# Eight modulation blocks a unit, output weights loaded in pairs, and the halo tile's last output products moved behind the first tile's rows

## The chip, the cores and the metric

The kernel runs on the 8 cores of one Trainium2 chip. Each core computes one 128-row tile of the output and shares nothing with the others during the run. The time is device microseconds of the slowest core. Engines: PE multiplies matrices, DVE and ACT work on vectors, POOL is GpSimd, SP issues the DMAs.

## What is computed

Two layers over x (1024 rows, 1024 columns), with shift, scale and gate made from a vector c (adaLN "modulation"). Layer A is causal differential attention with 8 heads, layer B sliding-window attention that reads a shared K/V:

```python
shift, scale, gate = ada_modulation(c, a_ada_w[l], a_ada_b[l], 3)   # silu(c) @ w + b
u = rms_norm(h, a_norm_g[l]) * (1 + scale) + shift
q, k, v, z = jnp.split(u @ a_w_in[l], 4, axis=-1)
q, k = rms_norm(q, ...), rms_norm(k, ...)                # per head, before the scores
a = softmax(q1 k1 - slopes*dist) - lam * softmax(q2 k2 - slopes*dist)
o = rms_norm(a @ v, a_subln_g[l]) * (1.0 - lambda_init) * silu(z)
h = h + gate * (o @ a_w_out[l])                          # end of layer A
ukv = rms_norm(h, kv_norm_g) * (1 + kv_scale) + kv_shift # shared K/V for layer B
u   = rms_norm(h, b_norm_g[l]) * (1 + scale) + shift
q, z = jnp.split(u @ b_w_in[l], 2, axis=-1)
h = h + gate * (window_attention(q, k_s, v_s) * silu(z)) @ b_w_out[l]
```

## The kernel before

**Tiles.** A core needs layer A's output for two tiles of 128 rows: its own (t = 0, "first tile") and the one before it, which layer B's window reaches into (t = 1, "halo tile"). Keys and values are projected for all 8 tiles.

**Units.** `project(u, i)` for u = 0 to 7 gives head u's q, k, v and z of row tile i. Each unit has 8 weight chunks of 128 x 512 (chunk number k = 8u + c). While PE projects unit u, it does the attention of head h = u - 1 between the projections. Units 8 and 9 are the output weights (chunks 64 to 79), 10 and up are layer B's and are loaded in pairs (`load_wb`). A matrix product at full precision is made of three (`three`): a chunk is loaded into one of 4 buffers `raw`, ACT makes the high half (`split_high`, w_hi, L930), and DVE for odd chunks or POOL for even ones the low half (`split_low`, w_lo, L380), in a ring of 11.

**Order.** Every engine's order is written by hand, and every wait is on a semaphore. SP issues all DMAs, in its one order, so a load that waits holds back all loads behind it. `load_w(k)` waits until the low half of chunk k - 4 is made (`w_low`), since it takes its buffer.

**Modulation.** 48 later blocks of adaLN weights (512 KB each) are loaded into the two halves of `adabuf` and each reduced by one instruction of DVE (`later_modulation(u, i)`, L1314). `load_ada` of block k waits on `ada_done`, until block k - 2 is reduced. Unit 1 has 7 blocks, as every unit up to the sixth has, and the seventh has the last 6.

**Start of a unit.** DVE ends a unit with `keys_low(2u)` and `split_low(k + 11)`, which is chunk 3 of the next unit. The next unit starts with `scores(h, 0, 0)` and `project(u, 0)` (8 chunks of three 512-wide matmuls), and then `turn_keys(2h + 1)` (L592), which needs the normed keys of tiles 4 to 7 (`group_norm`, st, L1357). For these ACT copies out tile 7, squares (L955), and takes roots (L960, L962), and DVE sums (L1340).

**End of layer A.** After the last projection PE does head 7's attention between the products with the output weights: `out_a(t, half, heads)`. `turn_out(h)` transposes a head's output `ob` (L629). Head 7's products come last, for (0, 0), (0, 1), (1, 0), (1, 1), each raising `y_mm`. Then DVE multiplies by the gate (`gated`, L1609), adds x (`residual`, L1614), ACT squares the row (`row_squares`, L1179), DVE and ACT make the normed row `h_hat`, and PE turns it (`turn_rows`, L792). `keep_clock` are matmuls without use between them. `project_b` (L801) starts layer B.

The two lines on which SP's order hangs:

```python
sp.wait_ge(ada_done, k - 1)                                  # load_ada, block k
w_ready(sp, k - 2 * RAW if is_early(k - RAW) else k - RAW)   # load_w, chunk k
```

Of the kernel before, what the change touches and what calls it, by code (L numbers as in the profile page):

```python
# [41 lines left out]
U_OUT_A, U_BQ, U_BZ, U_OUT_B = 8, 10, 12, 14  # L42
ADA0 = 2 * KD
ADA_UNIT = 7
# [42 lines left out]
def flat(t):  # L87
    return t.rearrange("p a n -> p (a n)")

# [11 lines left out]
def build(nc, x_rows, par, par_rows, dist_a, dist_b, ada_w, w_all, w_b, w_kv, out):  # L101
    ctx = ExitStack()
    with ctx:
# [94 lines left out]
        gtab = late("gtab", [P, 2, D])  # L198
        h1 = late("h1", [P, 2, D])
        bias_b = late("bias_b", [P, B_HEADS, 2 * P])  # L200
        wkv = late("wkv", [P, KD, 2 * P])
        ub = late("ub", [P, KD, P])
# [134 lines left out]
        def raw_chunk(k):  # L337
            return (raw_early if is_early(k) else raw)[:, k % RAW, :]
# [47 lines left out]
        def _(sp):  # L386
# [25 lines left out]
            def load_ada(u, i):  # L412
                k = ADA_UNIT * (u - 1) + i
# [32 lines left out]
            for u in range(1, A_HEADS + 1):  # L446
# [3 lines left out]
                if u == 1:  # L450

                    load_ada(1, 2)
                    load_ada(1, 3)
                    load_w(k + 4)
                    load_ada(1, 4)
                    load_w(k + 5)
                    load_ada(1, 5)
                    load_ada(1, 6)
# [3 lines left out]
                elif u < A_HEADS:  # L462
# [5 lines left out]
                else:  # L468

                    sp.wait_ge(proj, A_HEADS * NT)  # L470
                    sp.dma_start(xr[:, :, :], x_rows[0:2 * P, :].rearrange("(t p) n -> p t n", p=P)).then_inc(xr_loaded, 16)
                    sp.wait_ge(weighed, 2 * A_HEADS - 2)
                    sp.dma_start(dist2[:, :], dist_b).then_inc(dist2_loaded, 16)
                    load_w(k + 4)
                    sp.dma_start(wkv[:, :, :], w_kv).then_inc(wkv_loaded, 16)
                for c in range(7 if u == 1 else 5, 8):
                    load_w(k + c)
            for m in range(4 * (UNITS - U_BQ)):
                load_wb(m)
# [6 lines left out]
        def _(pool):  # L486
# [49 lines left out]

            pool.wait_ge(dist2_loaded, 16)
            for j, head in enumerate(B_ORDER):
                if j % 4 == 0:
                    split_low(pool, 8 * (A_HEADS + 1) + j // 2)  # L540
# [8 lines left out]
        def _(pe):  # L549
# [268 lines left out]
            turn_rows(1)  # L818
            project_b(1, U_BQ + 1, ub, bq_mm)
# [106 lines left out]
        def _(act):  # L926
# [327 lines left out]
            row_squares(1)  # L1254
# [46 lines left out]
        def _(dve):  # L1301
# [27 lines left out]
            def later_modulation(u, i):  # L1329
                k = ADA_UNIT * (u - 1) + i  # L1330
# [489 lines left out]
```

## Time and profile before

| | us |
|---|---|
| median of 3 runs | 471.14 (470.58 to 473.06) |
| the profiled execution | 472.5 |
| its span, slowest core (core 4) | 470.7 |
| spans of the eight cores | 464.4 to 470.7 |
| PE busy | 440.1 (93%) |
| DVE busy | 342.7 (73%) |
| ACT busy | 254.7 (54%) |
| POOL busy | 90.1 (19%) |

Times in the profile are microseconds from the span's start, on core 4. A row of the timeline is start, duration, engine and line, operation, out<-in, count, and in brackets how long the engine had stood idle before it and which instruction released it. "Granted clock" is TensorE's, as a share of 2.4 GHz: 0.50 is the 1.2 GHz level.

### The profile page before, as it was taken

Reading aid. Unit: us, or ns where it says so; the run is one execution under the profiler, and the core shown is the slowest. Engines: PE = TensorE matmul, PEld = TensorE weight load, DVE = VectorE, ACT = ScalarE, POOL = GpSimd, SP = SyncE. Lnnn points to the kernel's source line nnn. Section 1 sums busy time; section 2 is a strip of 40 time slices with the busy share of each in tenths; the row PEclk is TensorE's granted clock in tenths of the full one; section 3 lists DMA queues with packets and bytes.
Section 4 is the critical chain, followed back from the end, with each engine's and each line's share of the span. In section 5 each row is a group of like instructions: output and inputs, shape, how many; then the busy total and the mean of one; then the engine's idle time right before and its main releaser. Section 6 shows DMA issues by size and latency. Waiting matters only on the chain.

```text
span 470.7 us, 7699 instructions; the slowest of 8 cores (464.4 to 470.7 us)
## 1 busy us (share of the span) xinstructions
PE 440.1 (93%) x2768; PEld 376.4 (80%) x2768; DVE 342.7 (73%) x731; ACT 254.7 (54%) x596; POOL 90.1 (19%) x86
## 2 busy tenths in 40 slices
PE   5899899979999999899999999999997799999996
PEld 4787788879899799689979979988996587474762
DVE  2599978898897888779788789888955727233542
ACT  5776666645465475446646555564664535423740
POOL 0000044043023104202401320330240820000110
PEclk9999999998999999989999999999999999999999
DMA  8999961544535553542464354165126519991001
GB/s 227 320 325 325 302 177 45 167 171 133 145 104 156 163 173 103 150 151 91 158 186 151 131 153 157 61 224 170 47 69 212 185 44 301 316 362 45 0 1 45
DMA packets 28198, 75.86 MB, mean 161 GB/s; under 512 B 3072, under 2 KB 3328, under 8 KB 27904
## 3 DMA queue, kind: packets, MB, share of 16 engines
q1 hardware_dynamic: 28160, 75.37, 50.9%
q8 instruction: 22, 0.36, 0.3%
q14 instruction: 16, 0.13, 0.1%
HBM read 74.84 MB, written 0.52 MB: 160 GB/s over the span
## 4 chain that ended last, share of the span: by engine, by line
PE 62%; DVE 21%; ACT 7%; DMA 6%; issue 3%; SPq 0%; DVEq 0%; ACTq 0%
PE ps L553 10%; PE ps L555 10%; PE ps L554 10%; PE ps L801 9%; PE ps L621 5%; DVE w_lo L380 5%; DMA raw<-w_all 4%; PE ps L612 3%; DVE ada L1314 3%; PE ps L604 2%; PE ps L605 2%; DMA x_row<-x_rows 2%; PE ps L672 2%; DVE u_lo L374 2%; PE ps L873 2%
## 5 line engine op out<-in xcount | busy, mean ns | idle before, releaser
L553 PE MATMUL ps<-w_hi,u_hi 128*128 128x256 f32 (+1 forms) x512 | 163.8, 320 | 5.4 <-DVE u_lo L374 3.2
L555 PE MATMUL ps<-w_hi,u_lo 128*128 128x256 f32 (+1 forms) x512 | 159.4, 311 | 0.0
L554 PE MATMUL ps<-w_lo,u_hi 128*128 128x256 f32 (+1 forms) x512 | 159.4, 311 | 0.0
L553 PEld LDWEIGHTS ps<-w_hi,u_hi 128*128 128x128 f32 x512 | 98.1, 192 | 14.3 <-DVE w_lo L380 4.4
L554 PEld LDWEIGHTS ps<-w_lo,u_hi 128*128 128x128 f32 x512 | 98.3, 192 | 5.2
L555 PEld LDWEIGHTS ps<-w_hi,u_lo 128*128 128x128 f32 x512 | 98.1, 192 | 5.4
L1314 DVE CUSTOM_DVE_ANT_0 adabuf<-adabuf,c_silu,prm 128x1024 f32<-128x1024 f32 x52 | 81.8, 1577 | 0.0
L380 POOL TENSOR_TENSOR w_lo<-raw,w_hi 128x512 fp32r<-128x512 f32 x35 | 49.4, 1413 | 79.7 <-ACT w_hi L930 68.7
L930 ACT ACTIVATE w_hi<-raw 128x512 fp32r<-128x512 f32 x76 | 46.2, 625 | 21.5 <-DMA raw<-w_all 21.4
L982 ACT ACTIVATE e<-e,negm 128x1024 f32<-128x1024 f32 (+1 forms) x31 | 33.8, 1094 | 32.7 <-DVE negm L1384 32.7
L380 DVE TENSOR_TENSOR w_lo<-raw,w_hi 128x512 fp32r<-128x512 f32 x41 | 38.3, 937 | 4.7 <-ACT w_hi L930 4.5
L948 ACT ACTIVATE st<-ps 128x256 f32<-128x256 f32 x64 | 24.2, 387 | 30.6 <-PE ps L555 30.4
L621 PE MATMUL ps<-st,aT 128*128 128x128 f32 x240 | 29.9, 278 | 0.0
L621 PEld LDWEIGHTS ps<-st,aT 128*128 128x128 f32 x240 | 28.8, 195 | 0.3 <-ACT aT L989 0.2
L604 PE MATMUL ps<-kk,qst 128*128 128x512 f32 (+1 forms) x64 | 26.3, 410 | 2.8 <-issue 2.3
L1384 DVE CUSTOM_DVE_ANT_0 e<-ps,bias,negm 128x512 f32<-128x512 f32 x31 | 22.1, 748 | 5.9 <-PE ps L605 5.8
L605 PE MATMUL ps<-kk,qst 128*128 128x512 f32 (+1 forms) x64 | 24.8, 388 | 0.0
L1384 DVE CUSTOM_DVE_ANT_0 e<-ps,bias 128x512 f32<-128x512 f32 (+1 forms) x31 | 18.7, 624 | 5.0 <-PE ps L605 3.6
L1368 DVE TENSOR_TENSOR kk<-ps,kk 64x512 fp32r<-64x512 f32 x16 | 10.9, 684 | 15.3 <-ACT kk L975 15.2
L612 PE MATMUL ps<-ident,e 128*128 128x128 f32 x120 | 15.8, 273 | 6.0 <-DVE e L1401 6.0
L1401 DVE SCALAR_TENSOR_TENSOR e<-e,ratio 128x1024 f32<-128x1024 f32 (+1 forms) x15 | 19.2, 1281 | 0.5
L504 POOL TENSOR_SCALAR ez<-ez 128x256 f32<-128x256 f32 x8 | 3.2, 399 | 84.0 <-ACT st L948 84.0
(205 smaller groups left out, 703.6 us busy)
## 6 DMA issues: line engine op xcount, KB each, us to landing
adabuf<-ada_w SPq DMA_DIRECT2D x52, 512.0 KB, 3.9
raw<-w_all SPq DMA_DIRECT2D x76, 256.0 KB, 3.5
ada<-ada_w SPq DMA_DIRECT2D x12, 512.0 KB, 13.2
wb_ring<-w_b SPq DMA_DIRECT2D x12, 512.0 KB, 13.3
x_row<-x_rows SPq DMA_DIRECT2D x8, 512.0 KB, 9.7
raw<-w_b SPq DMA_DIRECT2D x4, 512.0 KB, 8.5
wb_u<-w_b SPq DMA_DIRECT2D x4, 512.0 KB, 9.8
wb_late<-w_b SPq DMA_DIRECT2D x4, 512.0 KB, 10.1
```

The lines of the kernel that those rows point to most:

```text
L380: eng.tensor_tensor(w_lo[:, w_slot(k), :], raw_chunk(k), w_hi[:, w_slot(k), :].bitcast(F32), ALU.subtract).then_inc(w_low[k % 2], 1)
L553: pe.matmul(o, s_hi, w_hi[:, s, t], start=start, stop=False)
L554: pe.matmul(o, s_hi, w_lo[:, s, t], start=False, stop=False)
L555: return pe.matmul(o, s_lo, w_hi[:, s, t], start=False, stop=stop)
L604: pe.matmul(o, qst[:, 0, 2 * t + s, :], kk[:, s, lo:hi], start=True, stop=False)
L605: mm = pe.matmul(o, qst[:, 1, 2 * t + s, :], kk[:, s, lo:hi], start=False, stop=True)
L621: mm = pe.matmul(ps[:, B_OUT, t * P:(t + 1) * P], aT[:, j * P:(j + 1) * P], st[:, V0 + NT * (h % 2) + j, :], start=(j == t), stop=(j == NT ...
L801: mm = pe.matmul(ps[:, bank, :], rows[:, c, :], wb_chunk(n), start=(c == 0), stop=(c == KD - 1))
L930: act.activation(w_hi[:, w_slot(k), :], raw_chunk(k), ACT.Copy).then_inc(w_high[k % 2], 1)
L982: act.activation(e, e, ACT.Exp, scale=-1.0, bias=negm[:, t, s:s + 1], accum_out=lsum[:, t, s:s + 1]).then_inc(exped, 1)
L1314: dve.tensor_tensor_reduce(weights, weights, c_silu[:, :], 1.0, prm[:, C_ADAB + j:C_ADAB + j + 1], ALU.mult, ALU.add, mod[:, j:j + 1]).the ...
L1384: dve.tensor_tensor_reduce(e, ps[:, B_SCORE + s, lo - FW * c:hi - FW * c], bias[:, t, lo:hi], -1.0, negm[:, t, 2 + s:3 + s] if c else HUGE ...
```

## The change

Four things:

1. The modulation blocks are dealt out anew: 2 in unit 1, 8 in each of units 2 to 6, 6 in unit 7. The eighth, `later_modulation(u, 7)`, stands behind `split_low(k + 11)` at the unit's end.
2. SP's order in units 2 to 6: block (u, 7) is loaded behind chunk 4 of the next unit, block (u + 1, 0) behind that, then chunk 5, block (u + 1, 1), and chunks 6 and 7. In unit 1 only two blocks stand among the chunks.
3. The last eight output chunks (72 to 79) are loaded as four pairs into `raw_out`, over the space of `u_hi`, which is free once the projections are done. Four `split_low` of POOL come ahead of all sixteen `bias_b` instead of among them, and ACT does `keys_high` one split sooner.
4. Of head 7's products only those of the first tile come ahead of its rows. Those of the halo tile, `out_a(1, half, (7,))`, come behind `turn_rows(0)`; the gate's transposes all come ahead of `turn_out(7)`, and `out_a(1, 1, 2..6)` behind it in two parts. DVE gates the halo tile only behind `ub`, and ACT does `kv_rows(0)` ahead of `row_squares(1)`. `keep_clock` goes from 14 and 4 to 8 and none.

```diff
-ADA_UNIT = 7
+ADA_FIRST = 2
+ADA_UNIT = 8
+def ada_block(u, i):
+    return i if u == 1 else ADA_FIRST + ADA_UNIT * (u - 2) + i
...
-            for u in range(1, A_HEADS + 1):
+            for u in range(1, A_HEADS):
...
-                    for i in range(2, ADA_UNIT):
+                    for i in range(2, ADA_UNIT - 1):
                         load_ada(u, i)
                     load_w(k + 4)
-                    for i in range(2):
-                        load_ada(u + 1, i)
+                    load_ada(u, ADA_UNIT - 1)
+                    if u + 1 < A_HEADS:
+                        load_ada(u + 1, 0)
+                    load_w(k + 5)
+                    if u + 1 < A_HEADS:
+                        load_ada(u + 1, 1)
...
+            sp.wait_ge(proj, A_HEADS * NT)
+            for m in range(KD // 2):
+                k = OUT_PAIRED + 2 * m
+                arrived(sp, OUT_PAIRED - RAW + m)
+                sp.dma_start(raw_out[:, 2 * m:2 * m + 2, :], w_all[k:k + 2].rearrange("c p n -> p c n")).then_inc(w_loaded[m], 16)
...
             weigh(h, 1)
-            out_a(1, 1, range(2, h))
-
             pe.wait_ge(gate_cols, 1)
-            gate_as_rows(range(0, 4))
+            gate_as_rows(range(KD)).then_inc(gate_rows, 1)
             turn_out(h)
-            gate_as_rows(range(4, KD)).then_inc(gate_rows, 1)
+            out_a(1, 1, range(2, 4))
             pe.wait_ge(o_split, A_HEADS)
-            for t in range(2):
-                for half in range(2):
-                    out_a(t, half, (h,)).then_inc(y_mm, 1)
+            for half in range(2):
+                out_a(0, half, (h,)).then_inc(y_mm, 1)
+            out_a(1, 1, range(4, h))
...
-            keep_clock(3, 14)
+            keep_clock(3, 8)
             turn_rows(0)
-            keep_clock(3, 4)
-
-            pe.wait_ge(y_gated, 4)
+            for half in range(2):
+                out_a(1, half, (h,)).then_inc(y_mm, 1)
+
+            pe.wait_ge(y_gated, 2)
...
-            for j in range(8, 11):
+            for j in range(8, 10):
                 split_high(k + j)
             keys_high(2 * h + 1)
+            split_high(k + 10)
...
+            act.wait_ge(ub_mod, 1)
+            kv_rows(0, range(KD))
+            row_squares(1)
             row_seeds(1)
...
                 split_low(dve, k + 11)
+                later_modulation(u, 7)
...
             residual(0)
-            gated(1)
             row_variance(0)
...
             last.then_inc(ub_mod, 1)
+            gated(1)
+            residual(1)
```

How SP's list reads in unit 6, before, with the waits of each load (`adabuf` is a modulation block, `raw` a weight chunk):

```order
88 L420 DMA adabuf<-ada_w 128x1024 [waits ada_done] x5
89 L393 DMA raw<-w_all 128x512 [waits w_low_even]
90 L420 DMA adabuf<-ada_w 128x1024 [waits ada_done] x2
91 L393 DMA raw<-w_all 128x512 [waits w_low_odd]
92 L393 DMA raw<-w_all 128x512 [waits w_low_even]
93 L393 DMA raw<-w_all 128x512 [waits w_low_odd]
```

And in the changed kernel:

```order
89 L433 DMA adabuf<-ada_w 128x1024 [waits ada_done] x5
90 L406 DMA raw<-w_all 128x512 [waits w_low_even]
91 L433 DMA adabuf<-ada_w 128x1024 [waits ada_done] x2
92 L406 DMA raw<-w_all 128x512 [waits w_low_odd]
93 L433 DMA adabuf<-ada_w 128x1024 [waits ada_done]
94 L406 DMA raw<-w_all 128x512 [waits w_low_even]
95 L406 DMA raw<-w_all 128x512 [waits w_low_odd]
```

A third block's load now stands ahead of the last two chunks (c = 6 and 7).

DVE at the same place, from the last keys of a unit to the first scores of the next, before:

```order
L1368 TENSOR_TENSOR kk<-ps,kk 64x512
L1369 TENSOR_TENSOR kk<-ps,kk 64x512
L380 TENSOR_TENSOR w_lo<-raw,w_hi 128x512
L1384 ISA e,negm<-ps,bias 128x512
L1384 ISA negm 128x1
```

And in the changed kernel, units 2 to 6:

```order
L1386 TENSOR_TENSOR kk<-ps,kk 64x512
L1387 TENSOR_TENSOR kk<-ps,kk 64x512
L393 TENSOR_TENSOR w_lo<-raw,w_hi 128x512
L1332 ISA adabuf,mod<-adabuf,c_silu,prm 128x1024
L1332 ISA mod 128x1
L1402 ISA e,negm<-ps,bias 128x512
```

The modulation block has come in behind the low half of the chunk.

PE at the end of layer A, from the last `weigh` to layer B, before (`gcol` is the gate, `ob` head 7's output, `ident` alone is keep_clock, `h_hat` a normed row):

```order
L621 MATMUL ps<-st,aT 128x128 x7
...
L737 MATMUL ps<-ident,gcol 128x128 x4
L629 MATMUL ps<-ident,ob 128x128 x2
L737 MATMUL ps<-ident,gcol 128x128 x4
...
L649 MATMUL ps<-ident 128x128 x14
L792 MATMUL ps<-ident,h_hat 128x128 x8
L649 MATMUL ps<-ident 128x128 x4
L801 MATMUL ps<-raw,ub 128x512 x4
```

And in the changed kernel:

```order
L638 MATMUL ps<-st,aT 128x128 x7
L754 MATMUL ps<-ident,gcol 128x128 x8
L646 MATMUL ps<-ident,ob 128x128 x2
...
L666 MATMUL ps<-ident 128x128 x8
L807 MATMUL ps<-ident,h_hat 128x128 x8
L570 MATMUL ps<-w_hi,oT_hi 128x512
L571 MATMUL ps<-w_lo,oT_hi 128x512
L572 MATMUL ps<-w_hi,oT_lo 128x512
...
L816 MATMUL ps<-raw,ub 128x512 x4
```

The five products (15 rows) that stood between `weigh` and the gate's transposes are behind `ob`, and two products have gone from ahead of `h_hat` to behind it.

## Rows read from the trace of the kernel before

**Rows 1.** The page, busy time of PE: us, share of the span, instructions.

```profile
PE 440.1 (93%) x2768; PEld 376.4 (80%) x2768; DVE 342.7 (73%) x731; ACT 254.7 (54%) x596; POOL 90.1 (19%) x86
```

**Rows 2.** Timeline, PE, where it had stood at the starts of three units.

```profile
198.37 0.50 PE L553 MATMUL ps<-w_hi,u_hi 128*128 128x512 f32 x1 [2.00 <-DVE w_lo L380]
...
318.41 0.66 PE L592 MATMUL ps<-ident,st 128*128 128x128 f32 x4 [0.22 <-DVE st L1357]
...
357.21 0.66 PE L592 MATMUL ps<-ident,st 128*128 128x128 f32 x4 [0.21 <-DVE st L1357]
```

**Rows 3.** Timeline from 311 to 318, ACT, then DVE, then POOL.

```profile
312.04 1.25 ACT L930 ACTIVATE w_hi<-raw 128x512 fp32r<-128x512 f32 x2 [1.15 <-DMA raw<-w_all]
313.32 0.39 ACT L948 ACTIVATE st<-ps 128x256 f32<-128x256 f32 x1
313.74 0.63 ACT L955 ACTIVATE sq<-st 128x512 f32<-128x512 f32 x1
315.80 0.63 ACT L930 ACTIVATE w_hi<-raw 128x512 fp32r<-128x512 f32 x1 [1.43 <-DMA raw<-w_all]
...
311.18 1.63 DVE L380 TENSOR_TENSOR w_lo<-raw,w_hi 128x512 fp32r<-128x512 f32 x1
...
316.46 0.69 DVE L380 TENSOR_TENSOR w_lo<-raw,w_hi 128x512 fp32r<-128x512 f32 x1 [0.43 <-ACT w_hi L930]
...
317.66 0.69 DVE L1357 TENSOR_TENSOR st<-st,n_rs 128x512 f32<-128x512 f32 x1
...
313.37 1.30 POOL L380 TENSOR_TENSOR w_lo<-raw,w_hi 128x512 fp32r<-128x512 f32 x1 [1.12 <-ACT w_hi L930]
```

**Rows 4.** Timeline of SP's queue, the weight loads at the same place.

```profile
307.31 10.20 SPq L393 DMA_DIRECT2D raw<-w_all  x7
```

**Rows 5.** DMA view: loads, count, KB each, median us from issue to landing.

```profile
adabuf<-ada_w SPq DMA_DIRECT2D x52, 512.0 KB, 3.9
raw<-w_all SPq DMA_DIRECT2D x76, 256.0 KB, 3.5
...
xr<-x_rows SPq DMA_DIRECT2D x1, 1024.0 KB, 7.5
wkv<-w_kv SPq DMA_DIRECT2D x1, 1024.0 KB, 5.9
```

**Rows 6.** Windows: busy us of PE, PEld, DVE, ACT, POOL; granted clock, DMA, GB/s.

```profile
184.00:187.00 3.00, 3.00 (x28) 3.00 (x27) 1.42 (x3) 1.93 (x7) 0.00 (x0) 1.00 1.01 322
...
199.00:202.00 3.00, 2.81 (x11) 2.23 (x10) 1.77 (x4) 2.13 (x7) 0.00 (x0) 0.52 0.27 89
...
363.00:366.00 3.00, 2.87 (x7) 2.32 (x8) 1.99 (x6) 0.00 (x0) 1.68 (x2) 0.50 0.05 19
```

**Rows 7.** Timeline of the second unit: PE, DVE twice, POOL.

```profile
105.68 0.98 PE L612 MATMUL ps<-ident,e 128*128 128x128 f32 x7 [3.08 <-DVE e L1401]
...
101.26 1.28 DVE L1314 CUSTOM_DVE_ANT_0 adabuf<-adabuf,c_silu,prm 128x1024 f32<-128x1024 f32 x1
...
102.98 1.32 DVE L1394 SCALAR_TENSOR_TENSOR l0e<-lsum 128x1 f32<-128x1 f32 x1
...
101.43 2.87 POOL L500 TENSOR_SCALAR bias<-bias 128x2048 f32<-128x2048 f32 x1 [4.49 <-DVE negm L1384]
```

**Rows 8.** Timeline, end of layer A: ACT, PE, DVE.

```profile
360.42 0.57 ACT L974 ACTIVATE kk<-ps 64x512 fp32r<-64x512 f32 x1
...
363.13 0.76 PE L604 MATMUL ps<-kk,qst 128*128 128x512 f32 x1 [2.31 <-issue]
...
374.42 1.09 PE L612 MATMUL ps<-ident,e 128*128 128x128 f32 x8 [2.90 <-DVE e L1401]
...
386.88 0.38 PE L629 MATMUL ps<-ident,ob 128*128 128x128 f32 x2
...
389.42 1.32 DVE L1609 TENSOR_TENSOR h<-ps,gtab 128x512 f32<-128x512 f32 x2 [1.14 <-PE ps L555]
...
397.51 2.81 PE L801 MATMUL ps<-raw,ub 128*128 128x512 f32 x6 [0.24 <-issue]
```

More of the change, by code:

```diff
@@ L198, in build @@
         gtab = late("gtab", [P, 2, D])
+        raw_out = over(late_at[0] - 4 * KB, "raw_out", [P, KD, FW])
         h1 = late("h1", [P, 2, D])
+        ub = late("ub", [P, KD, P])
         bias_b = late("bias_b", [P, B_HEADS, 2 * P])
         wkv = late("wkv", [P, KD, 2 * P])
-        ub = late("ub", [P, KD, P])
         wb_u = late("wb_u", [P, 4, FW])
@@ L461, in _ @@
                         load_ada(2, i)
-                elif u < A_HEADS:
-                    for i in range(2, ADA_UNIT):
+                else:
+                    for i in range(2, ADA_UNIT - 1):
                         load_ada(u, i)
                     load_w(k + 4)
-                    for i in range(2):
-                        load_ada(u + 1, i)
[L468 to L476, printed above, removed]
-                    load_w(k + c)
-            for m in range(4 * (UNITS - U_BQ)):
+                    load_ada(u, ADA_UNIT - 1)
[4 more added lines that the diff above has]
+                        load_ada(u + 1, 1)
+                for c in range(7 if u == 1 else 6, 8):
+                    load_w(k + c)
+            sp.wait_ge(proj, A_HEADS * NT)
[3 more added lines that the diff above has]
+                sp.dma_start(raw_out[:, 2 * m:2 * m + 2, :], w_all[k:k + 2].rearrange("c p n -> p c n")).then_inc(w_loaded[m], 16)
+            sp.dma_start(xr[:, :, :], x_rows[0:2 * P, :].rearrange("(t p) n -> p t n", p=P)).then_inc(xr_loaded, 16)
+            sp.wait_ge(weighed, 2 * A_HEADS - 2)
+            sp.dma_start(dist2[:, :], dist_b).then_inc(dist2_loaded, 16)
+            for m in range(2):
+                load_wb(m)
+            sp.dma_start(wkv[:, :, :], w_kv).then_inc(wkv_loaded, 16)
+            for m in range(2, 4 * (UNITS - U_BQ)):
                 load_wb(m)
@@ L534, in _ @@
                     split_low(pool, last)
+            for k in range(OUT_PAIRED, OUT_PAIRED + KD, 2):
+                split_low(pool, k)
             pool.wait_ge(dist2_loaded, 16)
             for j, head in enumerate(B_ORDER):
-                if j % 4 == 0:
-                    split_low(pool, 8 * (A_HEADS + 1) + j // 2)
                 last = pool.tensor_scalar(bias_b[:, j, :], dist2[:, :], slope_b(head), 1.0, ALU.mult, ALU.mult)
@@ L1253, in _ @@
             row_normed(0)
-            row_squares(1)
             act.wait_ge(h_turned, 2)
@@ L1509, in _ @@
                 masked_max(0, 0, 0, s)
-            later_modulation(1, 2)
+            later_modulation(1, 0)
             for s in range(2):
                 masked_max(0, 0, 1, s)
-            later_modulation(1, 3)
+            later_modulation(1, 1)
             split_low(dve, 17)
@@ L1518, in _ @@
             group_sums(2)
-            later_modulation(1, 4)
             group_norm(2)
@@ L1522, in _ @@
                 masked_max(0, 1, 1, s)
-            later_modulation(1, 5)
             combine(0, 1)
             queries_low(1)
-            later_modulation(1, 6)
             keys_low(2)
@@ L1632, in _ @@
             residual(0)
-            gated(1)
             row_variance(0)
             row_roots(0)
-            residual(1)
             dve.wait_ge(h_turned, 1)
```

24 lines of the change are left out of this document (11 added, 13 removed).

## The prediction

> **What bounds the kernel now.** I read the page first: PE is busy 440.1 of 470.7 us [rows 1], so what counts is where PE stands still, and what stands late there. The chain of waits and the timeline show the same pattern at the start of each attention unit from the third (u = 2) on. PE turns the second half of the keys at L592, and in six of the seven cases it had to wait about 0.2 us for DVE's normed keys (st, L1357) [rows 2]. (In one of the six, before 199.58, it had stood 2.00 us for the last weight chunk just before.) Two of these seven starts are shown; all seven are at 119.28, 158.52, 199.58, 239.81, 279.31, 318.41 and 357.21, so a unit lasts 38.8 to 41.1 us. PE has no slack at this point, and DVE only just makes it. Going back from 318.41 [rows 3]: st at 317.66 came behind the low half of the last weight chunk (316.46), that behind ACT's high half (315.80), and that behind the chunk's DMA, on which ACT had waited 1.43 us. SP issued this DMA when DVE had finished split_low(k+11), at 311.18 + 1.63 = 312.8. So the path from one turn of keys to the next runs through SP's queue.
>
> Two other places have standstills of their own. In the second unit (u = 1) PE waits 3.08 us for combine(0,1) [rows 7]. At the end of layer A it waits 2.31 us until 363.13 and 2.90 us until 374.42 [rows 8].
>
> **1. Eight modulation blocks a unit: the load that SP is stuck behind.** From u = 2 to 6 DVE now takes an eighth block, later_modulation(u, 7), behind split_low(k+11), and SP's list has the load of block (u+1, 1) ahead of the last two weight chunks of the next unit, c = 6 and c = 7. The two blocks share a buffer, so this load waits until block (u, 7) is reduced. SP issues in order, so c = 6 and 7 wait too, though chunk 6 needs nothing that late: before, the seven weight loads from 307.31 ran through on their own waits, and c = 6 was in w_hi with the pair of splits at 312.04 [rows 3, 4].
>
> Worked out on the boundary at 318.41. split_low ends at 312.8, the block takes 1.28 [rows 7], so SP comes free at T = 314.2. From T, 512 KB of adaLN weights, then 256 KB and 256 KB must come in. A busy stretch moved 322 GB/s [rows 6], which is 1.6 us for 512 KB and 0.8 for each chunk. A 256 KB load alone takes 3.5 us to land and one of 512 KB 3.9 by the median [rows 5]. A fixed part of 1.9 to 2.4 and 322 GB/s give chunk 6 at T + 4.3 to 4.8, that is 318.5 to 319.0, and chunk 7 at 319.4 to 319.9. The nearest rows for 1 MB as one load are 5.9 (wkv) and 7.5 (xr) [rows 5], so the upper end for chunk 7 is 321.7. The lower end is that the three loads overlap fully, chunk 6 at T + 2.8.
>
> Now the chain behind chunk 6, with ACT's order: w_hi 0.63, copy_out 0.39, squares 0.63 [rows 3], done at about 320.3 for a landing at 318.6. DVE's sums 0.67 and variance 0.17 follow, to 321.1, ACT's two roots to 321.6, the Newton steps to 322.3, st 0.69, and PE turns keys at 323.1 instead of 318.41: +4.7. PE itself stands from the end of chunk 5 (316.3) until POOL's 1.30 us split of chunk 6 is done at 320.6, and again for chunk 7 until 321.8. Both ways end at the same time within 0.2 us. With the later landing it is +5.2; I take +4.8.
>
> To this comes the clock. After the 2.31 us standstill before 363.13 the granted clock was 0.50 in 363 to 366, that is the 1.2 GHz level, with matmuls 0.43 us apart instead of 0.23 [rows 6, 8]; after a 2.00 us standstill before 198.37 it was 0.52 in 199 to 202 [rows 2, 6]. Three us at half rate lose 1.5 us of work. Here part of it lies under PE's second wait, so I take 0.7 a boundary, and 0 and 1.6 as its ends.
>
> Five boundaries (u = 2 to 6): 5 x (4.8 + 0.7) = 27.5 us. The one at 199.58 was already late (DMA 4.9 us instead of 2.7, clock 0.52, unit 41.06 long); a longer stall covers some 2 us of that. Sum of this part **+25.5**, with ends from 5 x 3.0 - 2 = +13 to 5 x 7.2 = +36.
>
> The Trainium skill, page "DMA: Bandwidth & Descriptors", section "Anatomy of one DMA — SWDGE (gpsimd) path", fits a DMA as 2.0 us plus bytes over 436 GB/s; an estimate by it is 4.4 us for the 1 MB instead of my 5.2 to 5.7, and 4 to 6 us less over the five boundaries, so some 485.5 in all. This case's rows are slower than the fit for every size that they show (3.5, 3.9, 5.9), so the sum stays with them.
>
> **2. Two blocks instead of seven in the second unit.** Five blocks of 1.28 us leave DVE, 6.4 us. Hardly any of it was on the path. Block 4 ends at 98.17, but ACT's roots for the same norm end at 98.06, so DVE would have waited. Block 5, at 101.26, lies beside ACT's exps, after which DVE went on at 102.90 [rows 7]. What is on the path is the contention: POOL's bias halving took 2.87 us beside this block, against 1.9 in later units, and held DVE's L1394 for 1.32 us instead of 0.14. Without the block POOL ends about 0.9 us sooner: **-0.9**, ends 0 and -4.7 (all of the 3.08 us and the slow stretch behind it).
>
> **3. Output weights in pairs, keys_high ahead of split_high(k+10).** Before, ACT was held by the loads of chunks 73 and 74 and did keys_high only at 360.42; DVE finished the keys at 363.0 and PE stood until 363.13 [rows 8]. Now the pairs need only the end of the projections (about 350.3) and SP, which is free at 352; the first lands near 356.3, ACT splits 72 and 73 by 357.5 and does keys_high when PE's turn is over at 357.9. The keys are ready at 360.6, before PE gets there (360.8). The 2.31 us go, and so does the slow stretch, 1.5 us. PE's next wait, for combine(7,0) until 374.42, shrinks little, since DVE comes forward by the same amount. The contention of POOL there (L1394 1.15 us) goes in part, 0.4. The 16 bias tables of POOL (1.80 us for four at best) now come all behind the four splits and end near 382; their reader is at 430, so that is covered. **-4.2**, ends -2.5 (the clock drops at the next 2.9 us standstill instead) and -5.5.
>
> **4. Late output products behind the first tile's rows.** After weigh(7,1) PE had 3.4 us of products (out_a(1,1,2..6)) before turn_out; ob was ready at 385.4 but PE turned it at 386.88 [rows 8]. Now eight small transposes stand there, and PE turns at about 385.6: -1.3. gated(0), which began at 389.42 [rows 8], begins at 388.1 and the halo tile's gating no longer stands between residual(0) and the roots. turn_rows(0) comes at about 394.0 instead of 395.29. Behind it stand two products of 0.69 us, and ub is ready at 395.9 rather than 397.4, since residual(1) no longer stands ahead of it. project_b begins at about 396.5 instead of 397.51 [rows 8]: **-1.0**. Row 1 is next: ACT's kv_rows(0), 2.9 us, now stand ahead of row_squares(1), and h_hat of the halo tile is ready near 402.9, with PE due at 403.4. That is 0.5 us of cover; if it is gone the gain is gone: ends 0 and -1.5. The layer behind is PE's, and stays.
>
> **Sum.** The profiled execution took 472.5 us, 470.7 of it the span. 472.5 + 25.5 - 0.9 - 4.2 - 1.0 = 491.9. It was 1.4 over the median of the three runs (471.1), so I forecast **490.5**.
>
> **Rivals.** (a) *Loads overlap.* The three transfers behind T hardly delay one another, chunk 6 lands at T + 2.8 and the chain from there gives +3.0 a boundary: 15 - 2 - 6 = +7, **478**. For it: a chunk's 256 KB take 3.5 us by the median, nearly what 512 KB take. Against it: stretches with several loads run at 322 GB/s and no faster. 15%. (b) *Slow clock and slow transfers.* Every stall brings the whole 1.6 us of the half rate and transfers take as long as xr's 7.5: +36 - 5 less 1.4, **502**. For it: both standstills of 2.0 and 2.3 us were followed by it. Against it: the one of 2.90 before 374.42 was not. 14%. (c) *The boundary is hidden, and the change is faster*: **465**, from -0.9 - 4.2 - 1.0 alone. The mechanism is SP's queue at the same place: if chunk 7 still came in by 315.8, PE would not see the block. That needs 1 MB within 1.6 us after T. I know no row for it; it would happen only if block (u, 7) were reduced some 4 us earlier than I read, which decides it, since anything later costs PE directly. 6%. (d) *Nothing to measure*: three of the five boundaries hidden by luck in arrival, within 0.5% (about what a measurement of this kernel can tell from no change). 3%.
>
> **Chances.** 62% for the forecast with its own range of 483 to 498, 15%, 14%, 6% and 3% for the rivals. Faster by over 0.5%: 0.06, within: 0.03, slower: 0.91. The range of 8 in 10 runs from 478 to 502.
>
> **What would show it.** In the profile after: PE waits of some 4 us at chunk 6 in units 3 to 7 (POOL's w_lo) and about a further us at chunk 7; units 44 us long from turn to turn, but the last one (into layer A's end, no eighth block) still 39; SP's load of block (u+1, 1) waiting on DVE's modulation and both chunks landing 4 to 6 us behind it; PE's clock dipping once a unit; no wait at the scores near the old 363; and the span from the last turn of keys to project_b about 5 us shorter. The forecast is wrong if units stay at 39 us, or if the dips are absent and the stalls under 3 us.

## The result, and the profile after

| us | before | after |
|---|---|---|
| median of the runs | 471.0 | **497.0** |
| lowest to highest | 470.6 to 473.1 | 496.7 to 497.5 |
| profiled execution | 472.5 | 496.7 |
| its cores' spans | 464.4 to 470.7 | 486.4 to 494.8 |
| mean of its cores' spans | 467.2 | 489.9 |
| their granted clock | 0.987 to 1.000 | 0.972 to 0.979 |

The ratio is 1.054, with a 95% interval of 1.051 to 1.058: 5.4% slower. The forecast was 490.5, in a range of 478 to 502. In some executions the cores of one die show a lower granted clock and the time is longer; these are left out of all times, means and ratios here, which leaves a single run of experiment 7, while two of the four runs of experiment 3 still have two such cores (0.93 to 0.94).

The slowest core of the profiled execution is core 3 now (before: core 4). The page, busy time of the engines and the costliest group, beside [rows 1]:

```profile
PE 446.0 (90%) x2748; PEld 378.8 (77%) x2748; DVE 338.6 (68%) x731; ACT 254.7 (51%) x596; POOL 86.6 (17%) x86
...
L570 PE MATMUL ps<-w_hi,u_hi 128*128 128x256 f32 (+1 forms) x512 | 167.0, 326 | 22.2 <-POOL w_lo L393 17.2
```

The waits view of core 3: engine, line and the releaser, then us in total, how often, the longest (the last row is SP's queue).

```profile
PE ps L570 <- POOL w_lo L393: 17.2, 5, 3.6
PE ps L629 <- DVE e L1419: 3.9, 2, 2.1
...
SPq L433 <- DVE mod L1332: 126.0, 39, 6.4
```

The first row is new. Five times, once at each boundary from u = 2 to 6, PE stands for POOL's low half of a weight chunk. PE is also busy 5.9 us more than in [rows 1] although it does 20 fewer matmuls, so it ran at the lower clock for longer.

One boundary from all sides, timeline of core 3 from 334 to 346: SP's queue, then DVE, ACT, POOL and PE. The columns are start, us, engine and line, operation, and in brackets how long the engine had stood and for whom. It answers to [rows 3] and [rows 4].

```profile
336.90 0.33 SPq L433 DMA_DIRECT2D adabuf<-ada_w  x1
337.27 7.53 SPq L406 DMA_DIRECT2D raw<-w_all  x6
...
334.03 1.64 DVE L393 TENSOR_TENSOR w_lo<-raw,w_hi 128x512 fp32r<-128x512 f32 x1
335.59 1.27 DVE L1332 CUSTOM_DVE_ANT_0 adabuf<-adabuf,c_silu,prm 128x1024 f32<-128x1024 f32 x1
...
342.96 0.69 DVE L1358 TENSOR_REDUCE n_ssum<-sq 128x8 f32<-128x512 f32 x1 [4.14 <-ACT sq L972]
...
344.97 0.69 DVE L1375 TENSOR_TENSOR st<-st,n_rs 128x512 f32<-128x512 f32 x1
...
341.23 0.63 ACT L947 ACTIVATE w_hi<-raw 128x512 fp32r<-128x512 f32 x1 [6.24 <-DMA raw<-w_all]
341.88 0.38 ACT L965 ACTIVATE st<-ps 128x256 f32<-128x256 f32 x1
342.30 0.63 ACT L972 ACTIVATE sq<-st 128x512 f32<-128x512 f32 x1
342.83 0.61 ACT L947 ACTIVATE w_hi<-raw 128x512 fp32r<-128x512 f32 x1
...
341.93 1.27 POOL L393 TENSOR_TENSOR w_lo<-raw,w_hi 128x512 fp32r<-128x512 f32 x1 [6.81 <-ACT w_hi L947]
...
339.44 0.40 PE L572 MATMUL ps<-w_hi,u_lo 128*128 128x512 f32 x1
343.25 0.50 PE L570 MATMUL ps<-w_hi,u_hi 128*128 128x512 f32 x1 [3.41 <-POOL w_lo L393]
...
344.50 0.79 PE L570 MATMUL ps<-w_hi,u_hi 128*128 128x512 f32 x1 [0.21 <-DVE w_lo L393]
...
345.94 1.05 PE L609 MATMUL ps<-ident,st 128*128 128x128 f32 x4
```

Read it from the top. DVE ends block (u, 7) at 336.86 and SP issues the load of block (u+1, 1) at 336.90, at the same moment. The weight loads of chunks 6 and 7 follow at 337.27, and behind them, in the same row, the next unit's first four. Chunk 6 is in at 341.23, which is 4.3 us behind SP's release, ACT had stood 6.24 us for it, POOL splits it, and PE, which had ended chunk 5 at 339.84, starts again at 343.25 after 3.41 us.

The windows view of core 3, busy us of PE, PEld, DVE, ACT, POOL, then granted clock, DMA share, GB/s, in the stall, behind it, and behind an earlier one:

```profile
340.00:343.00 3.00, 0.00 (x0) 0.00 (x0) 0.04 (x1) 1.72 (x4) 1.07 (x1) 1.00 0.85 313
343.00:346.00 3.00, 2.53 (x7) 1.55 (x8) 2.86 (x8) 0.86 (x3) 0.20 (x1) 0.67 0.38 108
346.00:349.00 3.00, 3.00 (x15) 2.72 (x14) 1.58 (x4) 2.52 (x7) 0.00 (x0) 0.76 0.55 186
...
166.00:169.00 3.00, 3.00 (x12) 2.46 (x11) 1.67 (x3) 1.97 (x6) 0.00 (x0) 0.50 0.31 102
```

From 340 to 343 the queues moved 313 GB/s. That is more than the block and chunks 6 and 7: between 337 and 343 five loads came in, 1.57 MB, with two chunks of the next unit behind them. Chunk 7, issued at 337.7, landed 4.1 us later, 4.9 behind SP's release. After each stall the granted clock fell to the lower of the two levels. Behind the first one PE's 512-wide matmuls stand 0.42 us apart instead of 0.23:

```profile
165.93 0.63 PE L571 MATMUL ps<-w_lo,u_hi 128*128 128x512 f32 x1
166.35 0.63 PE L572 MATMUL ps<-w_hi,u_lo 128*128 128x512 f32 x1
```

The second unit and the end of layer A, rows of PE, DVE, SP and ACT on core 3 in order of what they show, which answer to [rows 7] and [rows 8]:

```profile
109.73 0.98 PE L629 MATMUL ps<-ident,e 128*128 128x128 f32 x7 [2.12 <-DVE e L1419]
...
108.00 0.36 DVE L1412 SCALAR_TENSOR_TENSOR l0e<-lsum 128x1 f32<-128x1 f32 x1
...
380.47 3.88 SPq L487 DMA_DIRECT2D raw_out<-w_all  x4
...
383.98 0.63 ACT L947 ACTIVATE w_hi<-raw 128x512 fp32r<-128x512 f32 x1 [1.08 <-DMA raw<-w_all]
...
386.60 0.66 PE L609 MATMUL ps<-ident,st 128*128 128x128 f32 x4 [1.47 <-DVE st L1375]
...
390.35 0.47 PE L621 MATMUL ps<-kk,qst 128*128 128x512 f32 x1
...
421.90 2.31 PE L816 MATMUL ps<-raw,ub 128*128 128x512 f32 x5
```

The wait for combine(0,1) shrank from 3.08 to 2.12 us, as DVE's instruction in front of it no longer takes 1.32 us but 0.36. The wait at the scores near the old 363 is gone. From the last turn of keys (386.60) to project_b (421.90) it is 35.3 us. But the last turn of keys itself now waits 1.47 us, behind the last output chunk that is loaded singly (chunk 71, 383.98), whose low half DVE makes just ahead of the normed keys. SP issued that load at 380.0 and the four paired loads from 380.47, and the window shows the queues full:

```profile
384.00:387.00 3.00, 1.53 (x9) 0.98 (x9) 2.25 (x8) 1.34 (x4) 0.00 (x0) 1.00 0.97 337
```

The DMA view, median us from issue to landing, beside [rows 5]:

```profile
adabuf<-ada_w SPq DMA_DIRECT2D x52, 512.0 KB, 3.6
raw<-w_all SPq DMA_DIRECT2D x68, 256.0 KB, 3.9
...
raw_out<-w_all SPq DMA_DIRECT2D x4, 512.0 KB, 6.8
```

### The profile page after: what moved, and what is told of

It is laid out like the page before. It is cut to its first block, busy times and chain, and to the rows that moved or that the text cites. A ratio compares the mean times of both kernels' runs of the same rounds, so it can differ in the third digit from the quotient of the medians.

```text
span 494.8 us, 7656 instructions; the slowest of 8 cores (486.4 to 494.8 us)
## 1 busy us (share of the span) xinstructions
PE 446.0 (90%) x2748; PEld 378.8 (77%) x2748; DVE 338.6 (68%) x731; ACT 254.7 (51%) x596; POOL 86.6 (17%) x86
## 4 chain that ended last, share of the span: by engine, by line
PE 59%; DVE 20%; DMA 8%; ACT 7%; issue 4%; SPq 1%; POOL 1%; DVEq 0%; ACTq 0%
PE ps L570 10%; PE ps L571 10%; PE ps L572 10%; PE ps L816 8%; PE ps L638 5%; DVE w_lo L393 5%; DMA raw<-w_all 4%; PE ps L629 3%; DMA x_row<-x_rows 3%; DVE ada L1332 2%; DVE adabuf L1332 2%; PE ps L621 2%; PE ps L689 2%; PE ps L622 2%; DVE u_lo L387 2%
## 5 line engine op out<-in xcount | busy, mean ns | idle before, releaser
L570 PE MATMUL ps<-w_hi,u_hi 128*128 128x256 f32 (+1 forms) x512 | 167.0, 326 | 22.2 <-POOL w_lo L393 17.2
L947 ACT ACTIVATE w_hi<-raw 128x512 fp32r<-128x512 f32 x68 | 41.1, 623 | 38.8 <-DMA raw<-w_all 38.3
L393 POOL TENSOR_TENSOR w_lo<-raw,w_hi 128x512 fp32r<-128x512 f32 x31 | 43.5, 1404 | 96.6 <-ACT w_hi L947 96.6
L393 DVE TENSOR_TENSOR w_lo<-raw,w_hi 128x512 fp32r<-128x512 f32 x37 | 32.9, 894 | 1.5 <-ACT w_hi L947 1.2
L1358 DVE TENSOR_REDUCE n_ssum<-sq 128x12 f32<-128x768 f32 (+1 forms) x16 | 13.1, 816 | 24.5 <-ACT sq L972 24.5
L621 PE MATMUL ps<-kk,qst 128*128 128x512 f32 (+1 forms) x64 | 25.5, 399 | 0.5 <-DVE negm L1402 0.4
L622 PE MATMUL ps<-kk,qst 128*128 128x512 f32 (+1 forms) x64 | 24.3, 379 | 0.0
L689 PE MATMUL ps<-x_diag,x_row 128*128 128x128 f32 x128 | 17.2, 297 | 5.5 <-DVE x_diag L1454 5.5
L689 PEld LDWEIGHTS ps<-x_diag,x_row 128*128 128x128 f32 x128 | 16.3, 209 | 7.4 <-DVE x_diag L1454 7.4
```

What stands on the lines that cost most here:

```text
L393: eng.tensor_tensor(w_lo[:, w_slot(k), :], raw_chunk(k), w_hi[:, w_slot(k), :].bitcast(F32), ALU.subtract).then_inc(w_low[k % 2], 1)
L570: pe.matmul(o, s_hi, w_hi[:, s, t], start=start, stop=False)
L621: pe.matmul(o, qst[:, 0, 2 * t + s, :], kk[:, s, lo:hi], start=True, stop=False)
L622: mm = pe.matmul(o, qst[:, 1, 2 * t + s, :], kk[:, s, lo:hi], start=False, stop=True)
L689: mm = pe.matmul(ps[:, x_bank(t) + d // 4, (d % 4) * P:(d % 4 + 1) * P], x_row[:, t, d * P:(d + 1) * P], x_diag[:, t, :], start=True, stop ...
L947: act.activation(w_hi[:, w_slot(k), :], raw_chunk(k), ACT.Copy).then_inc(w_high[k % 2], 1)
```

## The experiments

Each stands against the kernel before on the same chip. There the kernel before took 471.6 (median of 11 runs, beside experiments 1, 2, 3 and 7), 472.1 (22 runs, beside 4, 5 and 6) and 472.3 us (19 runs, beside 8, 9 and 10). The slowest core differs from run to run, so I also give the mean over the eight cores' spans and over the runs compared, "mean of cores". It is 467.1 for the kernel before (467.6 on the last chip) and 490.0 for the changed one, which ran only on the first chip, where the kernel before's profile has 467.2; the slowest core, taken in the same way, is 470.2 and 495.2.

**1. The load last.** The changed kernel with one load moved in SP's list:

```diff
                     load_w(k + 5)
-                    if u + 1 < A_HEADS:
-                        load_ada(u + 1, 1)
                 for c in range(7 if u == 1 else 6, 8):
                     load_w(k + c)
+                if 1 < u < A_HEADS - 1:
+                    load_ada(u + 1, 1)
```

> The changed kernel, with SP's load of modulation block (u+1, 1) put behind chunks 6 and 7 instead of ahead of them, in units 2 to 6; the eighth block stays where it is on DVE. Theory Q (the wait in SP's queue holds back chunks 6 and 7): the stalls at chunk 6 of about 3.5 us go, and what is left of a boundary is DVE's own 1.3 us for the block ahead of the sums and st, about 1 us each, so units of 39.5 to 40.5 us and some 470 us in all (467 to 474). Rival D (the block's time on DVE at the tight place is the cost): 493 to 497, units stay near 44. Rival L (the load and its bytes compete with the chunks, not the wait): the load still comes at once behind them, so little of it is left: like Q, but then experiment e3 must stay slow.

Measured: 469.7 us, ratio 0.995 (0.992 to 0.998), mean of cores 464.5. Units u = 2 to 6 are 39.3 to 40.4 us long instead of 43.5 to 46.2. SP's queue and PE on core 3, at one boundary and at a turn of keys:

```profile
303.72 5.86 SPq L406 DMA_DIRECT2D raw<-w_all  x3
310.45 0.33 SPq L433 DMA_DIRECT2D adabuf<-ada_w  x1
...
197.12 0.66 PE L609 MATMUL ps<-ident,st 128*128 128x128 f32 x4 [0.24 <-DVE st L1375]
```

The weight loads now run through from 303.72, and the modulation load goes out when DVE ends its block (310.42), behind them. PE's five waits for POOL are gone. The same bytes, the same work on DVE: **the whole of 25.5 us (490.0 - 464.5) is the place of one load in SP's order.** The page of the slowest core (core 4) shows what it consisted of:

```profile
PE 435.7 (94%) x2748; PEld 371.6 (80%) x2748; DVE 339.2 (73%) x731; ACT 255.0 (55%) x596; POOL 87.9 (19%) x86
```

With the same 2748 matmuls PE is busy 446.0 us in the changed kernel. By the means over the eight cores of the two profiled executions it is 444.6 against 434.7, so 10.0 of the 26.2 us between their mean spans (489.9 and 463.7) are matmuls at the lower clock, 2.0 us a boundary, and 16.2 are standstill, 3.2 us a boundary.

**2. The load between the chunks.** The same load behind chunk 6, ahead of chunk 7.

```diff
                     load_w(k + 5)
+                    load_w(k + 6)
                     if u + 1 < A_HEADS:
                         load_ada(u + 1, 1)
-                for c in range(7 if u == 1 else 6, 8):
-                    load_w(k + c)
+                load_w(k + 7)
```

> The changed kernel, with SP's load of block (u+1, 1) put between chunks 6 and 7: half of the dose. Theory Q: chunk 6 is as early as in the kernel before, chunk 7 lands about 4.3 to 4.8 us behind the block's end, and from its landing to the turn of the keys it is 2.6 us, so a boundary costs 2.9 us instead of 4.8 and hardly any slow clock: 482 to 488 us. Rival D: 493 to 497, since DVE's order is unchanged.

Measured: 488.7 us, ratio 1.036 (1.030 to 1.042), mean of cores 480.9, units of 41.2 to 45.5. So 16.4 of the 25.5 us remain when chunk 7 alone stands behind the load, more than the half that I had expected. On core 0, the fastest, at one boundary:

```profile
320.34 1.36 ACT L947 ACTIVATE w_hi<-raw 128x512 fp32r<-128x512 f32 x2 [0.90 <-DMA raw<-w_all]
326.54 0.63 ACT L947 ACTIVATE w_hi<-raw 128x512 fp32r<-128x512 f32 x1 [3.76 <-DMA raw<-w_all]
...
327.94 0.50 PE L570 MATMUL ps<-w_hi,u_hi 128*128 128x512 f32 x1 [1.73 <-DVE w_lo L393]
329.15 0.66 PE L609 MATMUL ps<-ident,st 128*128 128x128 f32 x4 [0.24 <-DVE st L1375]
```

Chunk 6 is through at 321.7, chunk 7 only at 326.54, and PE stands 1.73 us for it; over all cores and boundaries it is 1.6 to 4.5 us. The late chunk holds the path whichever of the two it is; the stall shrinks here by the one chunk of projection that PE can do meanwhile. Mean clocks of 0.979 to 0.989 say that the shorter stalls still cost clock.

**3. The block early.** SP's order as in the changed kernel; DVE reduces block (u, 7) right behind block 6, ahead of queries_low, so that the load of (u+1, 1) has nothing to wait for.

```diff
                 later_modulation(u, 6)
+                later_modulation(u, 7)
                 queries_low(u)
...
                 split_low(dve, k + 11)
-                later_modulation(u, 7)
```

> The changed kernel, with SP's order kept as it is and DVE's eighth block moved from behind split_low(k+11) to behind block 6, ahead of queries_low(u), where DVE stood idle 1.2 us. Theory Q: the buffer is free about 7 us sooner, SP never stands on it when chunks 6 and 7 are due, units of 39 us, 464 to 467 us in all. Rival D: the same, as the block has left the tight place. Rival L (bytes of the load in the way of the chunks): units stay well over 40 us, 480 or more.

Measured: 491.3 us, ratio 1.044 (1.034 to 1.053), mean of cores 481.9; the two whose cores agree have 487.9 and 480.1. **A miss**: I had taken the block's own load for ready. The waits view of core 3:

```profile
DVE adabuf L1332 <- DMA adabuf<-ada_w: 18.0, 5, 4.5
...
PE ps L609 <- DVE qst L1379: 12.1, 5, 3.3
```

and its timeline, SP and DVE:

```profile
317.35 0.33 SPq L406 DMA_DIRECT2D raw<-w_all  x1
317.72 1.05 SPq L433 DMA_DIRECT2D adabuf<-ada_w  x2
...
321.58 1.28 DVE L1332 CUSTOM_DVE_ANT_0 adabuf<-adabuf,c_silu,prm 128x1024 f32<-128x1024 f32 x1 [3.17 <-DMA adabuf<-ada_w]
```

SP's list has the load of (u, 7) behind chunk 4's, which waits for its buffer until 317.35. The load goes out at 317.72 and DVE stands for it until 321.58, with queries_low behind it and PE behind that. One wait in SP's queue had been exchanged for another, by the same mechanism one load earlier. Experiment 8 tests this reading.

**4. The old deal of blocks.** The changed kernel with 7 blocks in each unit, the second one too, and SP's old list for them; paired output weights and the rows' order stay. The core of it, against the changed kernel:

```diff
-ADA_UNIT = 8
+ADA_UNIT = 7
...
-                    for i in range(2, ADA_UNIT - 1):
+                    for i in range(2, ADA_UNIT):
                         load_ada(u, i)
                     load_w(k + 4)
-                    load_ada(u, ADA_UNIT - 1)
-                    if u + 1 < A_HEADS:
-                        load_ada(u + 1, 0)
+                    for i in range(2):
+                        load_ada(u + 1, i)
                     load_w(k + 5)
-                    if u + 1 < A_HEADS:
-                        load_ada(u + 1, 1)
...
                 split_low(dve, k + 11)
-                later_modulation(u, 7)
```

> The changed kernel with the modulation blocks dealt out and loaded as before (7 a unit), so only parts 3 and 4 of the change: output weights in pairs, keys_high sooner, the halo tile's products behind the first tile's rows. By the prediction's terms -4.2 and -1.0 against the kernel before: 465.9 us (464 to 468), with the stretch from the last turn of keys to layer B's first product 35 us instead of 40. If the stretch is 35 us but the total does not fall by 5, the gain is given back in layer B.

Measured: 469.7 us, ratio 0.996 (0.993 to 0.999), mean of cores 463.9: -3.2 from before, where -5.2 had been forecast. **A miss**: the time lies above the expected 464 to 468. On every core there are 35.0 to 35.3 us from the last turn of keys to project_b in a repetition of this kernel (experiment 9), against 37.4 to 40.3 before.

**5. The rows' order alone.** The kernel before with part 4 of the change only: on PE, ACT and DVE the first tile's rows ahead of the halo tile's products (PE's part shown).

```diff
             weigh(h, 1)
-            out_a(1, 1, range(2, h))
             pe.wait_ge(gate_cols, 1)
-            gate_as_rows(range(0, 4))
+            gate_as_rows(range(KD)).then_inc(gate_rows, 1)
             turn_out(h)
...
+            for half in range(2):
+                out_a(0, half, (h,)).then_inc(y_mm, 1)
+            out_a(1, 1, range(4, h))
...
             turn_rows(0)
-            keep_clock(3, 4)
+            for half in range(2):
+                out_a(1, half, (h,)).then_inc(y_mm, 1)
```

> The kernel before with part 4 alone (late output products of the halo tile behind the first tile's rows). By the term: -1.0 us (0 to -1.5). The rival is that the second row, whose squares now stand behind ACT's kv_rows(0), comes too late for PE, and the gain is zero.

Measured: 470.5 us, ratio 0.997 (0.994 to 1.000), mean of cores 465.7: -1.5, where -1.0 had been forecast. The interval of the time reaches 1, so the gain shows only in the mean of cores.

**6. Pairs alone.** Experiment 4 with the edit of experiment 5 undone too: of the change only part 3 is left, the output weights in pairs.

> The kernel before with part 3 alone (pairs, the four splits ahead of the bias tables, keys_high ahead of split_high(k+10)). By the term: -4.2 us (-2.5 to -5.5), the 2.3 us wait at the scores and the slow clock behind it gone. The rival is that the clock drops at the next standstill instead: then -2.5.

Measured: 470.3 us, ratio 0.995 (0.991 to 0.998), mean of cores 464.9: -2.3, where -4.2 had been forecast. What was not forecast shows at the last turn of keys, PE on core 4:

```profile
357.36 0.66 PE L611 MATMUL ps<-ident,st 128*128 128x128 f32 x4 [1.94 <-DVE st L1377]
```

This unit is 40.5 us long there and 40.4 on core 1. Without the pairs (experiment 5) the last unit is 38.7 to 39.4 on all cores. So part 3 has a price at the last boundary that comes and goes by core; what it goes with is said in the next section.

**7. Both moves.** The edits of experiments 1 and 3 together: the block early, the load last.

> Both moves together: the load of block (u+1, 1) behind chunks 6 and 7, and the eighth block early on DVE. Theory Q: as e3 within 1 us, 464 to 467 us, since one of the two is enough. If e3 is slower than this by over 1 us, the load's bytes do get in the way of the chunks (rival L). It is also the candidate for a version faster than both kernels.

Measured: 484.0 us in a single run, mean of cores 478.5, and so no ratio. That is far above the expected time. Though chunks 6 and 7 are no longer held back by this load, DVE still sat 14.9 us in five waits for the early block's load on core 6, whose granted clock was 0.999 in the profile (14.8 to 20.5 us over the eight cores). The expectation missed for the same reason as experiment 3.

**8. The block early, and its load early too.** Experiment 3, and in SP's list the load of (u, 7) ahead of chunk 4's:

```diff
-                    load_w(k + 4)
                     load_ada(u, ADA_UNIT - 1)
+                    load_w(k + 4)
```

> SP's order of the changed kernel with one more swap: the load of block (u,7) stands ahead of chunk 4's load, and DVE takes block (u,7) right behind block 6; all bytes and all work are the same. In the kernel that only moved the block, DVE sat 18.0 us in 5 waits for that load (3.17 us at 321.58), because SP came to it only behind chunk 4's load. Theory (both orders cost by a wait on the other): block (u,5) ends near 314.4 in that trace, so the load may start then and land 3.9 us later, at 318.3, where the block before it ends at 318.4; DVE's idle time on modulation loads falls from 18 us to under 3, the units u = 2 to 6 are 38.8 to 39.6 us long, the mean of the cores' spans is 463.5 to 465 and the time 468 to 471. Rival (the block in front of queries_low costs by its own work, and 512 KB more ahead of chunk 4 delay the weights): units 40.5 to 42.5, cores 471 to 482, time 477 to 488.

Measured: 471.5 us, ratio 0.997 (0.994 to 1.000), mean of cores 465.4, units u = 2 to 6 of 38.8 to 41.2. In no core's profile does DVE wait for a modulation load. SP and DVE on core 3 at the boundary of experiment 3:

```profile
308.45 0.43 SPq L433 DMA_DIRECT2D adabuf<-ada_w  x1
310.52 8.16 SPq L406 DMA_DIRECT2D raw<-w_all  x6
...
305.47 1.28 DVE L1332 CUSTOM_DVE_ANT_0 adabuf<-adabuf,c_silu,prm 128x1024 f32<-128x1024 f32 x1
```

DVE takes the early block without a wait and ends it at 306.75, before SP comes to the load of (u+1, 1) at 308.45. The fix of experiment 3 is worth 16.5 us (481.9 to 465.4), or 14.7 from its 480.1, so it was the wait. Mean and time are 0.4 and 0.5 above their expected bands, and the longest units 1.6. The load of (u+1, 1) stands in the changed kernel's place, ahead of chunks 6 and 7: once it has nothing to wait for, the place and its 512 KB cost at most the 1.0 us by which the mean lies above experiment 9's.

**9. The old deal again.** The kernel of experiment 4 without a further edit, on one chip with experiment 8.

> The changed kernel with the old deal of modulation blocks, beside the kernel in which both block and load stand early, on one chip, to tell which deal is the faster one. The old deal has its second unit 36 us long instead of 35, and later units of 38.7 to 39.2 instead of about 39.3. If the new deal without its waits is worth the 0.9 us of the second unit, the other kernel is about 1 us faster; if its later units of one block more take that back, this one is faster by 0 to 2 us. By the cores' means so far (463.9 here, 464.5 for the new deal with its load last) I expect 463.9 again, a time of 469 to 471, and a difference within 1 us.

Measured: 469.7 us, ratio 0.992 (0.989 to 0.995), mean of cores 464.4, which is -3.2 from the 467.6 of the kernel before on that chip, as in experiment 4. By the mean of cores it is 1.0 below experiment 8. The same kernel gave a ratio of 0.996 in experiment 4, so differences of 0.4% in the time between such variants are not settled. The repaired deal (experiments 1 and 8) is at best equal to the old one.

**10. The deal alone.** The kernel before, with the new deal and SP's list for it, and nothing else of the change (the edit of experiment 4, the other way round, on the kernel before).

> The kernel before with the new deal of modulation blocks alone: 2 in the second unit and 8 in each later one, and SP's order of loads for them as the change has it; halo products, pairs of output weights and the last stage's order as before. Theory (the whole loss is in this part, and adds to the rest): the mean of the cores' spans is 467.1 + 25.5 (the difference of the changed kernel's 490.0 and the 464.5 of the kernel with the load last) + 0.6 = 493, the time 497 to 500, units u = 2 to 6 of 43.5 to 46 us, and the stretch from the last keys' turn to the first project_b 37.5 to 40 as before. Rival (part of the loss comes from the deal and the pairs together, through the last unit or the raw buffers): time under 492.

Measured: 499.8 us, ratio 1.055 (1.047 to 1.064), mean of cores 493.8, which is +26.2 from 467.6. This is on one chip with experiments 8 and 9. All of the loss is in this part, and it adds to the rest: the changed kernel's mean is 3.8 lower, about the 3.2 of parts 3 and 4.

```profile
PE ps L558 <- POOL w_lo L386: 21.6, 5, 5.0
```

The row is of core 3: the same five waits stand here.

## Why the prediction came out as it did

The time lay 6.5 us above the forecast and inside the range. The steps, by means of cores:

| step | forecast | measured | from |
|---|---|---|---|
| 1. the load that SP is stuck behind | +25.5 | +25.5 | 490.0 - 464.5, experiment 1 |
| 2. two blocks in the second unit (with eight later) | -0.9 | +0.6 | 464.5 - 463.9, experiments 1 and 4 |
| 3. and 4. pairs, rows' order | -5.2 | -3.2 | 463.9 - 467.1, experiment 4 |
| slowest core above the mean | 0 | +2.1 | 495.2 - 490.0 against 470.2 - 467.1 |

The table gives +3.5 over the forecast by the first three rows and +2.1 by the last. About 0.9 us more is in the base: the sum started at 471.1, the median of three runs, and the kernel before took 472.0 us by the mean of the 11 runs beside experiment 1 (472.1 and 472.7 on the other two chips). 490.5 + 3.5 + 2.1 + 0.9 = 497.0.

**Step 1 was right in its mechanism, and wrong in its split; that its sum agrees to 0.1 us is luck.** SP is released as block (u, 7) ends, chunk 6 lands 4.3 us later (forecast 4.3 to 4.8), PE stands from the end of chunk 5 to POOL's split. But a boundary cost 3.2 us of standstill and not 4.8. PE ended chunk 5 only 2.9 us behind SP's release (339.84), where I had 2.1, and chunk 7 followed with 0.2 us of wait where I had PE stand about a us more. And it cost 2.0 us of clock and not 0.7. I had let PE's second wait cover half the slow stretch. There was hardly a second wait, and the slow stretch lay over full work in all five (granted clock 0.50, 0.50, 0.55, 0.66 and 0.76 in the three us from 166, 211, 256, 301 and 346). The two errors cancel, and the 2 us that I took off at 199.58 hid the rest. The landing time, too, came out better than its working: the rows of [rows 5] and 322 GB/s leave a fixed part of 2.3 to 2.7 us and not 1.9 to 2.4, which would have put chunk 6 at 4.7 to 5.1.

The Trainium skill ("DMA: Bandwidth & Descriptors", section "Anatomy of one DMA — SWDGE (gpsimd) path") has a DMA that GpSimd issues as 2.0 us plus bytes over 436 GB/s; here SP issues them. An estimate by it for the 768 KB up to chunk 6 is 3.8 us behind SP's release, and 4.4 for the 1 MB up to chunk 7; the trace has 4.3 and 4.9, slower than the fit in both, but for chunk 7 faster than the 5.2 to 5.7 that I took from the rows. The 485.5 that the fit gave lay further from the result than the sum by rows.

**Step 2 found its 0.9 us and missed their price.** The second unit is 34.9 to 35.1 us long on every core instead of 35.9 to 37.1, and DVE's instruction at L1412 is 0.96 us shorter, which is the size forecast (experiments 1 and 4, which give the +0.6, ran on different chips). But in the repaired kernel (experiment 1) the units from the third on are mostly 39.3 to 40.1 long against 38.7 to 39.2 in experiment 9 (with some longer on both). The eighth block's 1.28 us of DVE is not free at the boundary even with SP's order mended. I had put the whole cost of the eighth block on SP's queue and named none on DVE.

**Steps 3 and 4 were sized on one core.** On core 4, from whose rows the sum was made, the stretch from the last turn of keys to project_b went from 40.3 to 35.1 us: -5.2, just the forecast. Core 4 was the longest there. On the others it had been 37.4 to 39.4, and there was less to gain. And part 3 took some back where I had seen nothing: on four cores (0, 3, 5 and 7) the last turn of keys waits 1.5 us, and the last unit is 39.5 to 40.9 us long and not 39.

On these four cores the load of chunk 71, ahead of the pairs, took 3.9 to 4.0 us to land; on the other four it took 2.5 to 2.7, though each issues its own four paired loads 0.4 us behind it. The four are each the core of its pair of neighbours (0 and 1, 2 and 3, and so on) that comes to these loads later, by 4.0 to 6.5 us. The traces of experiments 1, 4, 6 and 9 agree: their 13 cores with a wait of 1.4 us or more had landings of 3.9 to 4.4 us, all others 2.5 to 3.3, and each of the 13 comes later than its neighbour by 1.1 us or more. Against it: core 3 of experiment 2 (4.8 us) and core 2 of experiment 8 (3.5 us) came first and landed late too. So the neighbour's loads are the likely cause; no experiment moved them.

**The rivals.** Loads that overlap (478) are out: chunk 6 landed 4.3 us behind SP's release and not 2.8. The argument against it, that no stretch ran above 322 GB/s, did not hold even before: the busiest slice of that page has 362 GB/s, and 340.0 to 341.3 in the changed kernel has 366. Slow clock and slow transfers (502) were half right: the clock dipped after all five stalls, but chunks 6 and 7 were in after 4.3 and 4.9 us, not 7.5. (By its own terms, with 6.1 us of gains, this rival came to 501.) That the boundary is hidden (465) is out for the change as it stands, and experiments 1 and 8 show what would have made it true: the load behind the weights, or the block earlier and its own load with it. The text had named an earlier block as the point that decides; experiment 3 adds that the block's own load has to come with it.

**What stays open.** Why the slowest core is 5.2 above the mean after the change and 3.1 before. On core 3 the profiled execution has an opening 4.8 us longer than in experiment 1 (a turn of keys at 123.25 instead of 118.43), with this wait for the rows of x:

```profile
18.92 5.47 PE L689 MATMUL ps<-x_diag,x_row 128*128 128x128 f32 x32 [3.96 <-DVE x_diag L1454]
```

The change leaves that stretch alone, and core 3 of experiment 8 also reaches this turn of keys late (122.23) and does without the loss. In each pair of neighbouring cores of this execution one is 5 to 8 us longer than the other, and it is the one with the late chunk 71, which is 1.5 us of it. Whether the neighbour's loads do the rest was not tried.

## What to carry to other kernels

In a queue that issues in order, the place of a load is a cost of its own: ask of each entry what it waits for and when that is done, and of the entry behind it whether it can afford to wait as long. When work is moved to an earlier place, move its load too, or the stall moves with it (experiments 3 and 8: 15 to 16.5 us for the order of two lines). And size a gain on several cores, not on the slowest one of a single profile, since the slowest is also the one with the most to gain.

## What the runs showed of the hardware

A standstill of PE of 3.2 to 3.6 us was followed by the 1.2 GHz level each of the five times on core 3, and cost 2.0 us of work a time by the means over the cores, 60% on top of the stall itself. A wait of 2.12 us in the second unit (at 109.73) was not: the granted clock was 1.00 in 109 to 112, and so it was in 387 to 390 behind the wait of 1.47 us. The length alone does not tell: in the kernel before, standstills of 2.00 and 2.31 us were followed by the lower level and one of 2.90 us was not [rows 6, 8].

```profile
109.00:112.00 3.00, 2.27 (x20) 2.28 (x21) 1.33 (x2) 1.51 (x4) 0.00 (x0) 1.00 0.00 0
```

Of loads in a busy queue the size says little: the paired 512 KB loads took 6.8 us to land by the median where the modulation blocks of 512 KB took 3.6 in the same run. And the same 256 KB load at the same place of the same program took 3.9 to 4.0 us on four cores and 2.5 to 2.7 on the other four.
